# A streamed decoder layer: the odd weight chunks are issued by ACT on a second DMA queue

## The edit

SP leaves out the odd chunks but the last one (233), which it still issues in two halves. ACT issues chunks 1, 3, 5, 7, 9 and 11 as its first instructions, and each later odd chunk at the head of the step nine chunks earlier in its own program, after the same wait for the slot. The slots, the semaphores of the slots and what TensorE does are the same.

```diff
@@ SP
                 if kind == "XX":
                     sp.dma_start(xo[:, 8 * c:8 * c + 8], a["x_oth"][c].rearrange("p (k n) -> p k n", k=8)).then_inc(others_in[c], 16)
                     continue
+                if c % 2 and c < NC - 1:
+                    continue
                 if c >= RAW:
                     sp.wait_ge(chunk_done, c - RAW + 1)
                 if c == NC - 1:
@@ ACT
+            def load_odd(c):
+
+                if c >= RAW:
+                    act.wait_ge(chunk_done, c - RAW + 1)
+                act.dma_start(raw[:, c % RAW], a["w"][c]).then_inc(loaded[c % RAW], 16)
+
+            for c in range(1, RAW, 2):
+                load_odd(c)
             act.wait_ge(own_in, 16)
             act.activation(actT[:, :, 0:NO], xs[:], ACT.Copy).then_inc(own_ready, 1)
             for c in range(NC):
+                ahead = c + RAW - FOLD
+                if ahead % 2 and RAW <= ahead < NC - 1:
+                    load_odd(ahead)
                 for group in PROJ:
                     if c == LAST[group] + FOLD:
                         shift_low(group)
```

## The program it belongs to

```python
h = x @ w_in                                   # 2048 -> qa ka va qb kb vb ga gb
o_a = window_attention(rope(qa), rope(ka), va, sinks)
o_b = softmax_over_dilations(dilated_attention(rope(qb), rope(kb), vb))   # dilations 1, 4, 16
mix = (sigmoid(ga) * (o_a @ w_branch_a) + sigmoid(gb) * (o_b @ w_branch_b)) @ w_out
h = layer_norm(ALPHA * x + mix)
u = square(relu(h @ w_ff1 + b_ff1))            # 2048 -> 8192
y = layer_norm(ALPHA * h + u @ w_ff2 + b_ff2)  # 8192 -> 2048
# also returned: the new rows of K and V, and the part of each cache that is kept
```

## Baseline

| | |
|---|---|
| time, median of 3 runs | 831.04 us (827.91 to 832.26) |
| time of the profiled execution | 827.01 us |
| span of its slowest core | 825.2 us |
| TensorE busy | 648.8 us (79%) |
| ACT busy | 64.8 us (8%) |
| queue of SP's loads (q1) | 247.87 MB, 89.1% of the 16 engines |
| queue of GpSimd's loads (q0) | 14.30 MB, 7.2% |
| chain that ended last | DMA 63%, TensorE 35% |

### Its profile

One profiled execution on the slowest core, in us unless ns is written; L12 is line 12 of the kernel. 1 busy time (PEld: TensorE's weight loads), 2 busy tenths in 40 slices (PEclk: granted clock), 3 DMA queues, 4 the chain that ended last, 5 costly groups with the idle time before them and its releaser, 6 DMA issues.

```text
span 825.2 us, 6308 instructions; the slowest of 8 cores (813.1 to 825.2 us)
## 1 busy us (share of the span) xinstructions
PE 648.8 (79%) x2668; PEld 216.8 (26%) x2668; DVE 91.3 (11%) x202; ACT 64.8 (8%) x145; POOL 21.5 (3%) x63
## 2 busy tenths in 40 slices
PE   4699999999999999677768677676666666666674
PEld 0353333322333443122123132121122122112221
DVE  0110040010404120120130000000000000000004
ACT  0000100200013132120100000000000000000000
POOL 5000000000011000000000000000000000000000
PEclk9888888888999999997989999999999999999998
DMA  9999998896999999999999999999999999999992
GB/s 274 343 321 170 320 286 251 273 316 239 328 344 334 332 340 332 348 338 318 340 344 347 337 334 346 344 342 328 345 348 344 327 348 345 347 324 346 347 344 92
DMA packets 35844, 262.58 MB, mean 318 GB/s; under 512 B 4304, under 2 KB 4336, under 8 KB 5504
## 3 DMA queue, kind: packets, MB, share of 16 engines
q1 hardware_dynamic: 34472, 247.87, 89.1%
q0 software_dynamic: 1344, 14.30, 7.2%
HBM read 261.30 MB, written 7.73 MB: 326 GB/s over the span
## 4 chain that ended last, share of the span: by engine, by line
DMA 63%; PE 35%; DVE 1%; SPq 0%; issue 0%; ACT 0%
DMA s_raw<-in_w_dram 63%; PE psum L785 17%; PE psum L789 14%; PE psum L867 1%; PE psum L831 1%; PE psum L908 0%; SPq L253 0%; DVE s_xn L763 0%; PE psum L893 0%; DVE s_r L759 0%; PE psum L984 0%; PE psum L954 0%; DVE s_bst L664 0%; DVE s_r L662 0%; PE psum L855 0%
## 5 line engine op out<-in xcount | busy, mean ns | idle before, releaser
L785 PE MATMUL psum<-s_raw,s_actT 128*40 128x512 f32 (+3 forms) x1152 | 288.5, 633 | 88.4 <-DMA s_raw<-in_w_dram 87.4
L785 PE MATMUL psum<-s_raw,s_uT 128*40 128x512 f32 (+1 forms) x512 | 124.6, 604 | 50.1 <-DMA s_raw<-in_w_dram 50.1
L785 PEld LDWEIGHTS psum<-s_raw,s_actT 128*40 128x40 f32 (+1 forms) x1152 | 80.4, 133 | 267.7 <-issue 163.4
L789 PE MATMUL psum<-s_raw,s_xo 128*112 128x512 f32 (+2 forms) x256 | 117.3, 618 | 0.0
L785 PEld LDWEIGHTS psum<-s_raw,s_uT 128*40 128x40 f32 (+1 forms) x512 | 30.9, 127 | 129.2 <-issue 128.1
L789 PEld LDWEIGHTS psum<-s_raw,s_xo 128*112 128x112 f32 (+1 forms) x256 | 44.7, 181 | 72.0 <-issue 68.9
L705 DVE TENSOR_TENSOR s_scratch<-psum,s_vecs 128x160 f32<-128x160 f32 x16 | 5.2, 324 | 357.3 <-PE psum L1001 357.3
L785 PE MATMUL psum<-s_raw,s_mT 128*40 128x512 f32 x128 | 33.5, 652 | 13.5 <-DMA s_raw<-in_w_dram 13.4
L476 ACT ACTIVATE s_ue<-psum 104x512 f32<-104x512 f32 x16 | 9.6, 597 | 359.4 <-PE psum L785 359.4
L785 PE MATMUL psum<-s_raw,s_oT 128*40 128x512 f32 x96 | 23.0, 598 | 10.3 <-DMA s_raw<-in_w_dram 10.2
L330 ACT ACTIVATE s_tmp_lo<-psum 40x512 f32<-40x512 f32 (+1 forms) x16 | 9.3, 580 | 125.1 <-PE psum L785 65.2
(11 more groups left out here) (177 smaller groups left out, 220.2 us busy)
## 6 DMA issues: line engine op xcount, KB each, us to landing
s_raw<-in_w_dram SPq DMA_DIRECT2D x233, 1024.0 KB, 33.1
s_kvc<-in_kT_b_dram POOLq DMA_DIRECT2D x1, 2304.0 KB, 16.6
s_kvc<-in_v_b_dram POOLq DMA_DIRECT2D x1, 2304.0 KB, 15.1
out_keep_b_dram<-in_cache_b_dram POOLq DMA_DIRECT2D x1, 2016.0 KB, 20.4
s_xo<-in_x_oth_dram SPq DMA_DIRECT2D x2, 896.0 KB, 26.7
s_raw<-in_w_dram SPq DMA_DIRECT2D x2, 512.0 KB, 29.9
out_keep_b_dram<-in_cache_b_dram POOLq DMA_DIRECT2D x1, 480.0 KB, 10.1
s_xs<-in_x_own_dram SPq DMA_DIRECT2D x1, 320.0 KB, 3.2
```

The costliest lines, as they stand in the source:

```text
L785: mm = pe.matmul(out[low:low + x.shape[-1], 0:cols], x, w[:, t], start=first and t < 2, stop=last and t >= tiles - 2)
L789: mm = pe.matmul(other[0:x.shape[-1], 0:cols], x, w[:, t], start=first and t == 0, stop=last and t == tiles - 1)
```

## A guess before measuring

The prediction took the weight stream to bound the start and last 560 us, TensorE the middle. A start 6.7 us later, with nothing else counted, gave 831.0 + 6.7 = 837.7 us; it predicted 837 us, range 828 to 844 us.

## Measured

The edit cost 1.3% of the run time.

The kernel became slower: 840.0 us (839.9 to 845.4, 4 runs) against 830.1 us (827.9 to 832.3, 4 runs) on the same chip, a ratio of 1.0132 with a 95% interval of 1.0084 to 1.0179. The profiled execution took 839.87 us, with a span of 838.1 us on its slowest core, 12.9 us more than before. The run of 845.4 us was a slow one, with one die's cores at a lower clock, and the ratio leaves it out.

What follows compares the result with a forecast made beforehand.

Steps and rivals of the forecast that it cites:

- The length of the delay: At the start, 8576 KB instead of 6336 KB pass before chunk 4 has landed, delaying TensorE's long stretch by 6.7 us.
- Nothing gives the delay back.: After the start, TensorE's long stretch begins later with all slots full behind it, so the whole 6.7 us remains.
- The end stays as it was.: At the end, SP issues the last two chunks and ACT's queue is empty by then, so no change.
- I expect nothing from a second queue: In the stage bound by loads, one queue already has DMA share 1.00 and 341 GB/s, so no gain.
- The way to the other side: Last 560 us: 2% over 341 GB/s from two rings gives back 11 us (826 us); faster by over 0.5%: 0.13.
- ACT's issues should cost little.: On ACT, 8% busy, issues come when slots are free; a queue of about six chunks hides a late one.
- The sum: Over the whole kernel, the only counted cost is the later start, 6.7 us added to 831.0 us.

Runs made afterwards that it cites:

- the start alone: Against the kernel before, ACT issues only chunks 1 to 11 odd, SP all others: 833.0 us against 832.5 us, ratio 1.001; on another chip 0.9999.

## Afterwards

### Why the prediction was right in direction and short in size

The main cause of the slowdown is the late start, and that afterwards, on the slowest cores, TensorE sets the pace while the loads stand still for full slots. Smaller parts are a longer end and a few us that stay open. With six odd chunks at once on a second queue, the chunk that TensorE's long stretch waits for lands later: in the slowest cores the stretch began at 38.1 us and not at 30.7 us, and at 203 us the distance was still 7.5 us of the 12.9 us in which the two profiled spans differ. With the kernel made bound by TensorE in its first 200 us, by 96 extra products, moving only chunks 1 to 11 odd to ACT cost 10.2 us (885.6 against 875.3 us) and the whole change 10.9 us. These kernels ran at a clock of 1.00 in that stretch and not at the 0.81 of the slowest cores before, but under the same two conditions, a busy TensorE and loads that stand still.

- **The length of the delay.** The prediction said that 8576 KB and not 6336 KB pass before chunk 4 has landed, 6.7 us more at 341 GB/s. Measured on the slowest cores: 7.4 us. That this is so near is in part luck. When the stretch began the core had moved 10.97 MB where it had moved 9.03 MB before, 1.94 MB more and not 2.29 MB (2240 KB), and it moved them at a mean of 289 and 295 GB/s and not at 341: the two misses pull opposite ways. The count by KB served in a second case too: with the first half of x_oth moved to the head of ACT's queue, 6784 KB by the same count, the stretch began at 32.3 us in the mean of the cores, on another chip. The Trainium skill, "DMA: Bandwidth & Descriptors", section "Queues, rings and completion order", says that each DMA engine takes turns between the queues that have work, packet by packet. The trace agrees as to even shares: between 10 and 38 us, with work waiting in both, ACT's queue moved 4.14 MB and SP's 3.92 MB, at 42.6% and 43.9% of the engines. The turns by packet themselves are not seen in it.

- **"Nothing gives the delay back."** This was the step that was too wide. It was read from one core, the slowest, and holds for cores like it: granted clock 0.81 from 60 to 200 us, TensorE busy for all 140 us, loads held back by full slots (DMA share 0.92, 267 GB/s before and 259 after). On a core at 1.00, the full 2.4 GHz, the DMA engines are busy nearly all the time, before and after, and TensorE's late start only uses up slots that were filled ahead. On two chips where no core stayed at 0.81, chunks 1 to 11 odd on ACT alone made the stretch start at 36 to 40.5 us and left TensorE busy for all 140 us, but the DMA engines had no pause (0.99 or 1.00), and the time changed by a ratio of 1.001 (0.999 to 1.0031) and 0.9999 (0.9981 to 1.0018). The whole change cost 0.4% (1.0016 to 1.0065) on one of them and not 1.3%. So the forecast of 837 us hung on a clock that the prediction didn't name, and that the compared chip had it is luck too. The 0.81 lies between the two levels of 1.2 and 2.4 GHz. The Trainium skill, "TensorE: Matmul & The Clock Gate", section "Seeing it yourself", tells of a peak-current limit that takes a die to 13/16 of the clock. The number agrees (0.8125), but the trace doesn't agree that it is the whole die: before the change cores 6 and 7 had 0.81 between 60 and 200 us while cores 4 and 5 of the same die had 1.00.

- **"The end stays as it was."** Wrong by 1.8 us. I argued that ACT's queue is empty when the last two chunks come. It was not: chunk 231 on it landed at 821.2 us, beside chunk 232 on SP's, so the last wait for a load was followed by 16 products, 3.63 us, and not by 8, 1.92 us. From the landing of the last load to the end of a core it was 12.6 or 12.7 us before and 14.7 us after, in the mean of the cores. With the last 14 chunks and the first 12 back on SP, and 104 loads still on ACT, the ratio was 1.0000 (0.998 to 1.002). With only the first 12 back it was 1.0024 (1.0011 to 1.0036), on another chip. The two times alone don't settle it, but the end itself does: 12.6 us from the last landing with the last 14 chunks back on SP, 13.9 us with only the first 12 back.

- **"I expect nothing from a second queue" in the stage bound by loads.** Right: 339 GB/s between 400 and 600 us, before 341, at a DMA share of 1.00 both times. The way to the other side, two queues that keep the engines fuller, did not happen. The Trainium skill says in "DMA: Bandwidth & Descriptors", section "Issuing engines are not separate DMA queues", that DMAs of several issuers interleave on the same 16 engines, and that issuing from several saves only the time of issuing. The trace agrees, by the numbers just given.

- **"ACT's issues should cost little."** Right: the median issue on ACT took 334 ns, and ACT's waits for its main work are the same (359.4 and 359.8 us before its evictions in the feed-forward part).

- **What stays open.** The sum was 6.7 us and the measured rise of the medians 9.9 us; the two profiled spans differ by 12.9 us, as the profiled execution before was a fast one (827.0 us, and the median is 830.1 us). The parts that follow are parts of the 12.9 us. The end gives 1.8 us of what goes beyond the sum and the longer delay 0.7 us. Between 203 us and the last load the slowest core lost another 3.6 us. The two slowest cores differ in the length of the stream by nearly that much (from the 63rd landing to the last 538.0 us before and 541.4 us after), but the means over the cores are 538.8 and 540.8 us, and on another chip the whole change had 541.2 us where the start alone had 540.8 us. So a cost of the second queue in the long stream isn't shown. Moving the first half of x_oth forward still left 0.5% (1.0023 to 1.0081) near full clock, some 4 us, of which the end is 3.0 us (15.6 against 12.6 us). Why more cores were at 0.81 in the profile of the changed kernel (six against two) wasn't shown either: on other chips neither the start alone nor the whole change brought it about.

### What to carry to other kernels

Splitting a stream of loads over two queues changes the order in which they land: everything that the second queue may issue at once competes with what the first needs next, so count the KB ahead of the first critical load in both queues together. Where DMA engines already show a share of 1.00, a second queue has nothing to give, and chunks of the two that land together can lengthen the end (here from 12.6 to 14.7 us in the mean): let one queue have the last chunks. Before saying that a delay passes through to the end, look at each core and not only the slowest one: it passes where TensorE never waits and the loads stand still for full slots, and is absorbed where the loads never stop, even if TensorE never waits there either.

### What I had not expected of the hardware

One queue held SP itself back, and two did not. The loads of `raw` issued by SP, before (duration of an issue, ns, min/median/max):

```profile
L253 SPq DMA_DIRECT2D s_raw<-in_w_dram x233: 327/2332/10847, 1.2 to 777.9; - x117
```

after, SP's and ACT's:

```profile
L255 SPq DMA_DIRECT2D s_raw<-in_w_dram x117: 327/328/782, 1.2 to 789.3; - x117
```

```profile
L492 ACTq DMA_DIRECT2D s_raw<-in_w_dram x116: 334/334/1092, 0.7 to 786.4; - x116
```

The median issue fell from 2332 to 328 ns, and it bought nothing, because SP has nothing else to do and the engines were never short of work in that stage.

The second is that TensorE's clock fell where it takes two chunks after each wait. Between 400 and 800 us, at full clock before (0.98 to 0.99 on six of the eight cores, 0.92 on two), it was 0.91 to 0.94 on all cores after, and 0.90 to 0.92 on another chip, while moving only the first six odd chunks left it at 0.96 to 0.99. Two queues don't always bring it about. With chunks 0 to 11 back on SP and the odd ones from 13 on ACT, cores 6 and 2 of one run, waits of TensorE between 400 and 800 us (us in total, times, longest):

```profile
PE psum L796 <- DMA s_raw<-in_w_dram: 124.9, 110, 2.8
```

```profile
PE psum L796 <- DMA s_raw<-in_w_dram: 110.3, 57, 3.2
```

and their windows:

```profile
400.00:800.00 400.00, 269.81 (x1204) 82.94 (x1200) 17.30 (x45) 11.05 (x19) 0.00 (x0) 0.99 1.00 336
```

```profile
400.00:800.00 400.00, 286.46 (x1190) 94.69 (x1192) 18.45 (x47) 11.69 (x20) 0.00 (x0) 0.91 1.00 337
```

Core 6 waits for each chunk, as before, and keeps 0.99; core 2 works through two chunks, then waits about twice as long, and has 0.91. It moves no less in that stretch for it (337 and 336 GB/s), since loads set the pace there.
